# Weights unsplit: fp32 pairs in the two column halves for own-token units, plain fp32 for all-token units, and a longer weight ring

## The diff under test

No weight and no stationary is split: `w_hi`, `w_lo` and the low parts are gone. An all-token unit is 4 plain fp32 matmuls on the full array. An own-token unit is 2 fp32 matmuls with 64-column stationaries, the first slice into partitions 0 to 63 of the bank, the second into 64 to 127. The ring has 13 slots instead of 7, and the four late buffers join at tiles 41, 48, 50 and 58. A slot is free once its units are multiplied.

```diff
-RAW_SLOTS = 7
-UNIT_SLOTS = 4
-LATE_SLOTS = (35, 42, 44, 53)
+RAW_SLOTS = 13
+LATE_SLOTS = (41, 48, 50, 58)
...
-        A = sb("A", [P, KT, TQ + 2 * T], F32R)
+        own_x = sb("own_x", [P, KT, TQ])
+        A = sb("A", [P, KT, T])
...
-        w_hi = sb("w_hi", [P, UNIT_SLOTS, 2, CH], F32R)
-        w_lo = sb("w_lo", [P, UNIT_SLOTS, 2, CH], F32R)
...
                     for u in (2 * before[n], 2 * before[n] + 1):
-                        sp.wait_ge(unit_done, u + 1) if u in WHOLE else sp.wait_ge(lo_ready, splits_before(u) + 1)
+                        sp.wait_ge(unit_done, u + 1)
...
             def all_tokens(c, q, u):
                 for k in range(2):
                     for t in range(NT):
-                        for n, (part, w) in enumerate(((0, w_hi), (0, w_lo), (1, w_hi))):
-                            mm = pe.matmul(ps[:, BANK[c] + t, :], tokens(2 * q + k, part, t), w[:, s, k, :],
+                        mm = pe.matmul(ps[:, BANK[c] + t, :], A[:, 2 * q + k, t * P:(t + 1) * P],
+                                       raw[slot[u // 2]][:, 2 * (u % 2) + k, :], start=q == 0 and k == 0, stop=q == 7 and k == 1)
...
             def folded(stationary, bank, u, first, last):
-                if u in WHOLE:
...
-                        for n, w in enumerate((w_hi, w_lo)):
-                            mm = pe.matmul(ps[:, bank, :], stationary(k), w[:, splits_before(u) % UNIT_SLOTS, k, :],
-                                           start=first and k == 0 and n == 0, stop=last and k == 1 and n == 1)
+                for k in range(2):
+                    mm = pe.matmul(ps[k * TQ:(k + 1) * TQ, bank, :], stationary(k), raw[slot[u // 2]][:, 2 * (u % 2) + k, :],
+                                   start=first, stop=last)
...
+                        for j in range(2):
+                            for k in range(2):
+                                mm = pe.matmul(ps[k * TQ:(k + 1) * TQ, BANK[c], j * GV:(j + 1) * GV],
+                                               A_px[:, 2 * q + k, 2 * (c - GV0) + j, :],
+                                               raw[slot[u // 2]][:, 2 * (u % 2) + k, j * GV:(j + 1) * GV], ...
...
-            def split(u):                 # ScalarE, and its counterpart on VectorE
...
-                act.activation(w_hi[:, i % UNIT_SLOTS], raw[slot[n]][:, 2 * (u % 2):2 * (u % 2) + 2],
-                               ACT.Copy).then_inc(hi_ready, 1)
```

More of the change, by code:

```diff
@@ L80 @@
 TILES = U_END // 2
[L83 to L89, removed]
+LAST_ALL = max(u for u in range(U_OUT) if UNITS[u][0] in ALL_TOKENS)
 def ring():
@@ L175, in build_layer @@
         mem_v, mem_kT = memory[:, 0].rearrange("p (t c) -> p t c", t=NT), memory[:, 1].rearrange("p (h t) -> p h t", t=T)
+        na_place = next_place()
         na_v, na_kT = sb("na_v", [P, NT, CH]), sb("na_kT", [P, 4, T])
@@ L178, in build_layer @@
         gT = sb("gT", [4 * RANK, T])[:]
-        y_tmp = sb("y_tmp", [P, 4, TQ])[:]
+        rstd_diag = sb("rstd_diag", [P, NT, P])
         mem_qT, na_qT = sb("mem_qT", [P, MH, TQ]), sb("na_qT", [P, NH // 2, TQ])
@@ L215, in build_layer @@
         gla_place = next_place()
-        yT_s = sb("yT_s", [P, KT, P], F32R)
+        yT_s = sb("yT_s", [P, KT, TQ])
+        sb("gla_rest", [P, 1024])
         gate_place = gla_place[:]
-        gate_raw = following(gate_place, "gate_raw", [P, (KT + 1) * 2, RANK])
-        gate_s = following(gate_place, "gate_s", [P, (KT + 1) * 2, 2, RANK], F32R)
-        gate_flat = gate_s.rearrange("p k h r -> p (k h r)")
+        gate_raw = following(gate_place, "gate_raw", [P, KT, 2 * RANK])
         e_q = following(gla_place, "e_q", [P, GH, 2, TQ])
@@ L223, in build_layer @@
         gla_pT = following(gla_place, "gla_pT", [P, NT, GH, TQ])
-        x1T_s = following(A_place, "x1T_s", [P, KT, P], F32R)
-        hT_s = following(A_place, "hT_s", [P, 2, 4, P], F32R)
+        x1T_s = following(A_place, "x1T_s", [P, KT, TQ])
+        hT_s = following(A_place, "hT_s", [P, 2, 4, TQ])
         x1 = following(A_place, "x1", [P, 4, CH])
         gate_f, up_f = following(A_place, "gate_f", [P, CH]), following(A_place, "up_f", [P, CH])
-        silu_g, hidden = following(A_place, "silu_g", [P, 4 * TQ]), following(A_place, "hidden", [P, 4 * TQ])
-        x1_tmp = following(A_place, "x1_tmp", [P, 4, TQ])
-        x1_own, result = following(A_place, "x1_own", [TQ, 2, CH]), following(A_place, "result", [TQ, 2, CH])
+        silu_g = following(A_place, "silu_g", [P, 4 * TQ])
+        x1_own, result = following(na_place, "x1_own", [TQ, 2, CH]), following(na_place, "result", [TQ, 2, CH])
         ident = const[:, C_IDENT:C_IDENT + P]
@@ L252, in build_layer @@
         raw_landed = [sem(f"raw_landed{i}") for i in range(RAW_SLOTS + len(LATE_SLOTS))]
-        hi_ready, lo_ready, unit_done = sem("hi_ready"), sem("lo_ready"), sem("unit_done")
+        unit_done = sem("unit_done")
         raw_first, memT_first = sem("raw_first"), sem("memT_first")
@@ L262, in build_layer @@
         x_ssq, x_ssq_copied, rstd_x_ready = sem("x_ssq"), sem("x_ssq_copied"), sem("rstd_x_ready")
-        mT_hi, mT_lo, xT_hi, xT_lo = sem("mT_hi"), sem("mT_lo"), sem("xT_hi"), sem("xT_lo")
-        gate_hi, gate_lo, gates_done, gT_ready = sem("gate_hi"), sem("gate_lo"), sem("gates_done"), sem("gT_ready")
+        mT_ready, xT_ready, own_ready = sem("mT_ready"), sem("xT_ready"), sem("own_ready")
+        gates_done, gT_ready = sem("gates_done"), sem("gT_ready")
         diag_ready = sem("diag_ready")
@@ L279, in build_layer @@
         o_squared, o_summed, o_rstd, o_scaled = (sem("o_" + n) for n in "squared summed rstd scaled".split())
-        px, px_hi, px_lo = sem("px"), sem("px_hi"), sem("px_lo")
+        px, px_evac = sem("px"), sem("px_evac")
         r_T, r_evac, r_ready = sem("r_T"), sem("r_evac"), sem("r_ready")
         go_dup, go_squared, go_rstd, go_scaled = (sem("go_" + n) for n in "dup squared rstd scaled".split())
-        yT, y_ready, y_hi, y_lo = sem("yT"), sem("y_ready"), sem("y_hi"), sem("y_lo")
-        x1_added, x1_dup, x1_squared, x1T, x1T_copied, x1T_hi, x1T_lo = (
-            sem("x1_" + n) for n in "added dup squared T T_copied T_hi T_lo".split())
+        yT, y_ready = sem("yT"), sem("y_ready")
+        x1_added, x1_dup, x1_squared, x1T, x1T_copied = (
+            sem("x1_" + n) for n in "added dup squared T T_copied".split())
         sum_h_ready, rstd_h_ready = sem("sum_h_ready"), sem("rstd_h_ready")
-        gate_evac, gateT, silu_ready, up_evac, upT, h_ready, h_hi, h_lo = (
-            sem(n) for n in "gate_evac gateT silu_ready up_evac upT h_ready h_hi h_lo".split())
+        gate_evac, gateT, silu_ready, up_evac, upT, h_ready = (
+            sem(n) for n in "gate_evac gateT silu_ready up_evac upT h_ready".split())
         x1_kept, result_ready = sem("x1_kept"), sem("result_ready")
@@ L336, in _ @@
                 load(n)
-            sp.wait_ge(mT_lo, 8)
+            sp.wait_ge(mT_ready, 8)
             sp.wait_ge(squared, 4)
@@ L449, in _, with stationary @@
             link = linker(act, act_step)
-            def split(u):
[L453 to L461, removed]
-                act.activation(w_hi[:, i % UNIT_SLOTS], raw[slot[n]][:, 2 * (u % 2):2 * (u % 2) + 2],
-                               ACT.Copy).then_inc(hi_ready, 1)
-            def stationary_hi(b, gains, done):
+            def stationary(b, gains, done):
                 for k in (2 * b, 2 * b + 1):
-                    last = act.activation(A_parts[:, k, 0, :], stage_T[:, k, :], ACT.Copy,
+                    last = act.activation(A[:, k, :], stage_T[:, k, :], ACT.Copy,
                                           scale=vcol[:, gains + k:gains + k + 1])
@@ L508, in _ @@
                         act.wait_ge(memT_landed[u // 2], 16)
-                    stationary_hi(u, V_MEM, mT_hi)
-                if u not in WHOLE:
-                    split(u)
+                    stationary(u, V_MEM, mT_ready)
                 if 12 <= u < 20:
@@ L547, in _ @@
                     if h == 0:
-                        act.wait_ge(xT_lo, 8)
+                        act.wait_ge(own_ready, 8)
                         act.wait_ge(squared, 8)
@@ L603, in _ @@
                     act.wait_ge(px, i + 1)
-                    act.wait_ge(unit_done, UNITS.index((R1, i)) + 1)
+                    if i == 0:
+                        act.wait_ge(unit_done, LAST_ALL + 1)
                     for k in (2 * i, 2 * i + 1):
-                        last = act.activation(A_px[:, k, :, 0:TQ],
+                        last = act.activation(A_px[:, k],
                                               ps[:, PX_BANK[i], (k % 2) * T:(k % 2 + 1) * T]
@@ L609, in _ @@
                                               ACT.Copy, scale=vcol[:, V_ATTN + k:V_ATTN + k + 1])
-                    last.then_inc(px_hi, 1)
+                    last.then_inc(px_evac, 1)
                 if u == 91:
@@ L626, in _ @@
                         last.then_inc(go_squared, 1)
[L627 to L632, removed]
```

(115 more changed lines are left out.)

36 lines of the change are left out of this document (6 added, 30 removed).

## The computation

```python
proj = rms_norm(x, attn_norm) @ w_in            # x (256, 2048), w_in (2048, 5152)
g_q, g_k, g_v, g_r, g_f, g_b, n_q, n_k, n_v, m_q = split(proj)
kv   = rms_norm(mem, mem_norm) @ mem_wkv        # mem (256, 2048)
y    = concat(GLA(...), neighbourhood_attention(...), memory_attention(...))
x    = x + y @ w_out
h    = rms_norm(x, ffn_norm)
gate, up = split(h @ ffn_w13)                   # 2048 -> 2 x 5632
x    = x + (silu(gate) * up) @ ffn_w2           # all float32
```

## The kernel as it stood

| | before |
|---|---|
| time, median of 3 (lowest to highest) | 632.11 us (630.98 to 633.73) |
| profiled execution: span of the slowest core | 632.5 us |
| spans of the 8 cores | 624.9 to 632.5 us |
| granted TensorE clock, mean (die 0, die 1) | 0.986, 0.986 |
| PE, PEld, DVE, ACT, POOL busy | 86%, 60%, 77%, 65%, 13% |
| moved by DMA | 190.91 MB, mean 302 GB/s |
| GB/s in 15.8 us slices 28 to 39 of 40 | 333 to 351 |

### Its profile

One profiled execution on the slowest core, in us unless ns is written; L12 is line 12 of the kernel. 1 busy time (PEld: TensorE's weight loads), 2 busy tenths in 40 slices (PEclk: granted clock), 3 DMA queues, 4 the chain that ended last, 5 costly groups with the idle time before them and its releaser, 6 DMA issues.

```text
span 632.5 us, 6636 instructions; the slowest of 8 cores (624.9 to 632.5 us)
## 1 busy us (share of the span) xinstructions
PE 544.9 (86%) x2348; PEld 380.4 (60%) x2348; DVE 489.5 (77%) x517; ACT 411.0 (65%) x516; POOL 83.4 (13%) x57
## 2 busy tenths in 40 slices
PE   1798789998999998999998999878778777777797
PEld 0587568676878797666665566544445444444454
DVE  3987996689697597875689998887778777778655
ACT  3535464695576588755588887776767676667553
POOL 3819241030253010210100000000000000000000
PEclk9899799997999999999999999999999999999999
DMA  7969678755999888999999999999999999999991
GB/s 216 315 202 312 261 223 291 262 205 199 289 325 339 313 281 287 295 308 339 336 342 344 331 346 333 339 339 336 334 333 338 335 340 336 340 339 331 333 351 55
DMA packets 27761, 190.91 MB, mean 302 GB/s; under 512 B 3216, under 2 KB 3344, under 8 KB 5328
## 3 DMA queue, kind: packets, MB, share of 16 engines
q1 hardware_dynamic: 27728, 190.48, 90.0%
HBM read 190.21 MB, written 0.26 MB: 301 GB/s over the span
## 4 chain that ended last, share of the span: by engine, by line
PE 42%; DMA 32%; DVE 17%; ACT 5%; issue 2%; POOL 1%; SPq 0%; DVEq 0%; ACTq 0%; POOLq 0%
DMA raw<-wstream 31%; PE ps L915 18%; DVE w_lo L679 10%; PE ps L902 8%; PE ps L910 5%; DVE A L683 5%; ACT w_hi L462 4%; PE ps L922 3%; PE ps L1122 2%; PE ps L967 2%; PE ps L928 1%; DMA stage<-xT 1%; POOL squares L372 1%; DVE k_e L760 1%; PE ps L1031 1%
## 5 line engine op out<-in xcount | busy, mean ns | idle before, releaser
L679 DVE TENSOR_TENSOR w_lo<-raw,w_hi 128x1024 fp32r<-128x1024 f32 x235 | 293.8, 1283 | 78.5 <-ACT w_hi L462 78.0
L462 ACT ACTIVATE w_hi<-raw 128x1024 fp32r<-128x1024 f32 x235 | 239.8, 1053 | 109.1 <-PE ps L902 48.2
L915 PE MATMUL ps<-w_hi,x1T_s 128*128 128x512 f32 x336 | 150.3, 447 | 45.0 <-DVE w_lo L679 44.1
L915 PE MATMUL ps<-w_lo,x1T_s 128*128 128x512 f32 x336 | 132.5, 394 | 0.0
L902 PE MATMUL ps<-w_hi,A 128*128 128x512 f32 x320 | 109.0, 411 | 25.5 <-DVE w_lo L679 25.5
L915 PEld LDWEIGHTS ps<-w_hi,x1T_s 128*128 128x128 f32 x336 | 63.0, 187 | 109.1 <-DVE w_lo L679 100.7
L902 PEld LDWEIGHTS ps<-w_hi,A 128*128 128x128 f32 x320 | 62.9, 197 | 44.4 <-DVE w_lo L679 29.8
L915 PEld LDWEIGHTS ps<-w_lo,x1T_s 128*128 128x128 f32 x336 | 63.3, 189 | 9.1 <-issue 1.2
L902 PE MATMUL ps<-w_lo,A 128*128 128x512 f32 x160 | 64.8, 405 | 0.0
L915 PE MATMUL ps<-w_hi,hT_s 128*128 128x512 f32 x82 | 37.1, 453 | 6.4 <-DVE w_lo L679 6.4
L683 DVE SCALAR_TENSOR_TENSOR A<-stage,vcol,A 128x256 fp32r<-128x256 f32 (+1 forms) x48 | 35.4, 790 | 8.5 <-ACT A L467 8.5
(11 more groups left out here) (168 smaller groups left out, 675.9 us busy)
## 6 DMA issues: line engine op xcount, KB each, us to landing
raw<-wstream SPq DMA_DIRECT2D x124, 1024.0 KB, 17.3
k_e<-wstream SPq DMA_DIRECT2D x13, 1024.0 KB, 22.9
keys_gla<-wstream SPq DMA_DIRECT2D x13, 1024.0 KB, 26.7
memory<-wstream SPq DMA_DIRECT2D x12, 1024.0 KB, 25.5
stage<-wstream SPq DMA_DIRECT2D x11, 1024.0 KB, 28.0
stage<-xT SPq DMA_DIRECT2D x4, 512.0 KB, 8.6
stage<-xtok SPq DMA_DIRECT2D x1, 2048.0 KB, 10.5
stage<-memT SPq DMA_DIRECT2D x3, 512.0 KB, 13.4
```

Source lines behind the costliest of these rows:

```text
L462: act.activation(w_hi[:, i % UNIT_SLOTS], raw[slot[n]][:, 2 * (u % 2):2 * (u % 2) + 2], ACT.Copy).then_inc(hi_ready, 1)
L679: dve.tensor_tensor(w_lo[:, i % UNIT_SLOTS], raw[slot[u // 2]][:, 2 * (u % 2):2 * (u % 2) + 2], w_hi[:, i % UNIT_SLOTS].bitcast(F32), ALU. ...
L915: mm = pe.matmul(ps[:, bank, :], stationary(k), w[:, splits_before(u) % UNIT_SLOTS, k, :], start=first and k == 0 and n == 0, stop=last an ...
```

## Timing with the edit

Change in run time: -2.4%.

The changed kernel takes 617.22 us (the median of 615.87, 616.27, 618.18 and 659.35), beside 631.82 us for the kernel before: ratio 0.976, 95% interval 0.9736 to 0.9785. It is 14.6 us faster. The prediction was 603 us, with a range of 589 to 622.

The account below looks back on a forecast made before the run. Slots freed by splits and TensorE bound the early part, the weight stream the end: output projection at about 257 us, 338 us for 109 tiles (landed at 595), about 8 us tail, sum 603 us, range 589 to 622.

Parts of the forecast that it names:

- The stream bounds the second half, TensorE and the slots the first: Whole kernel: DMA 97% busy from 350 us; before, in the first 250 us, the queue waits for slots, splits and TensorE.
- TensorE's cost: Before the output projection: 40 all-token units cost 27 us more, own-token units give back about 3; busy 219 becomes 243 us.
- The idle time, mostly behind the splits: TensorE up to the output projection: of 31 us idle, nearly all behind the splits goes; start and attention-chain waits stay.
- hardly moved: Start of the output projection: about 257 us, after about 254 us in the kernel before.
- The strongest way to a slower kernel: Before the output projection: 56 own-token and value units cost 0.86 us more each, 48 us; about 650 us; slower: 0.09.
- Tile 65 is issued then: At the output projection's start, about 257 us: 109 tiles left, 338 us at 338 GB/s, the last landing at 595 us.
- The tail after the last tile: After the last tile lands: shrinks to about 8 us, with no split and units of 0.9 us.
- 17 slots instead of 11: Weight stream at the output projection's start: its lead moves from 11 slots to 17.

## Looking back

### Why the prediction was right, and where its sum was off

The change makes the kernel 14.6 us faster, 631.82 to 617.22 us; 603 us were predicted, inside the range of 589 to 622, but twice the gain that came. The main cause is the lead of the weight stream: with the changed kernel's ring cut from 13 slots back to 7, the time was 626.64 us beside 629.64 us for the kernel before, and by its ratio the changed kernel with 13 slots takes 614.5 us in that set, so that about 12 of the 15 us are the ring and about 3 us the splits.

- The stream bounds the second half, TensorE and the slots the first. This held. Leaving out 60 us of TensorE's work in the input projections took 16 us off the time (23 to 28 us off the spans of six of the eight cores); moving the queue's own waits for other transfers, 31.6 and 17.3 us long, changed nothing (614.41 us, beside those 614.5).
- TensorE's cost. An all-token unit was expected at 3.44 us instead of 2.76 and takes 3.53. An own-token unit was expected at 0.86 to 0.9 us, with the two column halves overlapping, and takes 0.86 in long rows of them. The idle time, mostly behind the splits (31 us in 250), shrank to 12. The output projection was expected at about 257 us and starts at 256 on the slowest core. But it was called hardly moved: on the eight cores it went from 249.1 to 253.8 us to 255.8 to 259.0 us, 6 us later in the mean. The strongest way to a slower kernel, halves that don't overlap and 650 us, didn't happen.
- "Tile 65 is issued then, 109 tiles of 1.049 MB are left, at 338 GB/s 338 us: the last lands at 595 us." This is the step that failed. Tile 65 was issued at 258.2 us, as the sum has it, but the last tile landed at 607.8. Two parts make up the 13 us on core 0. First, an issued tile isn't a moved one: the stream was last held up at 220 to 240 us (share 0.69), ran full from 240 us and still had a queue before it, so that 111.1 tiles and not 109 were left at 258 us; with the start at 258 instead of 257 us that is 7 us. Second, the stream doesn't end at full rate: it falls from 345 to 33 GB/s between 596 and 608 us. The 1.9 MB of that stretch would take 5.6 us at full rate and took 12, 6 us more. Core 0 is the extreme: over the eight cores the last weight came 1.2 to 5.7 us after its time at full rate, 3.0 us in the mean, and 111.6 tiles were left in the mean.
- The tail after the last tile was put at 8 us and is 6. And the sum was made from spans: the median time is 3.4 us above the span of 613.8, where before it lay 0.4 us below the span of 632.5. Of the 3.4 us, 1.4 are there because one of the four executions took 659.35 us; the profiled one took 615.87. Together 13 - 2 + 3 make the 14 us between 603 and 617.
- "17 slots instead of 11" also overstated what the ring adds. Before, a slot was free at the split, ahead of the multiplication, so 11 buffers could hold more lead than 11 do now (read from the code and the bytes, not isolated by a run): with equal rings the kernel before had 115.0 tiles left at 258 us, the changed one 115.8 (114.6 and 115.9 in the mean of the cores). Between the two kernels as they are, the difference is 3.9 tiles (3.0 in the mean), not 6.

The last three slots give little: 10 slots take 617.27 us, 13 by the ratio 614.5. The bytes show how: with 13 slots only 1.0 tile fewer is left at 258 us in the mean of the cores, 3 us: TensorE reaches the output projection 7 us later (255.8 to 259.0 us against 248.8 to 252.9), so fewer slots are free again by 258 us, and the queue has issued only 0.6 tiles more. Why it is later isn't settled. With 13 slots 13 loads lie ahead of `x` in the queue, and `x` is first used at 57 us instead of 48; but issuing `x` earlier brought nothing in a run on another chip (631.14 against 631.07 us), where little idle time was there to win and the clock was lower.

### What to carry to other kernels

Where a transfer stream bounds the later part of a kernel and compute the earlier part, the end is fixed by how many bytes have moved when the two change places: count them from the profile's GB/s rows, and read a change of buffers or of compute as bytes at that point. Do it on all eight cores: here they differ by more than a tile within one run. When buffers for a split give their room to the ring, ask too how early each slot is given back. A stall of the queue ahead of the last hold-up cost nothing here (waits of 31.6 and 17.3 us moved, 614.41 against 614.5 us). Plain fp32 with 64-column stationaries in the two column halves costs no more TensorE time than the two-part split here (0.86 against 0.92 us a unit), and it frees both elementwise engines; on the full array it costs 3.53 against 2.76 us.

### What the runs showed of the hardware

- A long stream over 16 DMA engines ends unevenly, but not more so with a deeper queue. The last weight came 1.2 to 5.7 us after its time at full rate on the eight cores with 13 ring slots (mean 3.0), 1.9 to 4.0 us with 10 (mean 2.9) and 0.7 to 6.2 us with 7 (mean 3.3).
- Less work for TensorE went with a lower clock. With half of most all-token units' matmuls left out it was busy 39 of the first 60 us and 30 of the next 40 on core 0; its granted clock was 0.86 and then 0.65, that is partly at 1.2 GHz, and 0.71 to 0.86 in the second stretch on six other cores. With the whole work it was 1.00 and then 0.87 to 1.00 on all eight. From 100 to 200 us, with no idle time in the records, the clock was back at 1.00 on six cores, but 0.81 and 0.87 on core 0 and as low on core 1. So part of the time left out came back as a slower clock, and cores 0 and 1, which set the time, ended 5 us or more after the others.
- Two fp32 matmuls of 512 columns, 64 columns of the array each, take 0.86 us together, the time of one on all 128 columns.
